# Encoder layer on eight cores: part of four norms' outputs moved from VectorE to GpSimd and ScalarE, and another order of the first loads, the first norm and its banks

## What was changed

Six outputs of norms (2, 0) and (3, 0) (j = 10 to 15, in `wout`) and eight of norms (3, 2) and (3, 3) (j = 8 to 15, in `ple`) are made in two steps: GpSimd multiplies `h` by `rstd` into `hrs`, and ScalarE scales that by the gain into `xn`. VectorE makes the others in fewer beats and builds the difference tiles earlier (the first at beat 14 of `wout`, or one in each of beats 12 to 15 of `ple`). At the start the second slab of x is issued only when the last part of the first has landed, the first weight goes ahead of it, and the second slab's norm of (0, 0) is made in one go, its eight sums behind the first group of matmuls. Groups 0, 1 and 2 of the plain thirds write bank pairs 0, 2 and 4 instead of 0, 2 and 0, and the pairs after them change parity. The bias tables and pass 1's x are issued at other units of the stream. Further hunks put the new counts of outputs into waits.

```diff
@@ -71,6 +71,8 @@
     ple(NPASS - 1, (NPASS - 1, 3))
 
 
+SECOND_X = (12, 13, 15, 16, 18, 19, 21, 22)
+
 BY_CHUNK = [(m, s) for m in range(8) for s in range(2)]
 BY_SLAB = [(m, s) for s in range(2) for m in range(8)]
 BARE = ((0, 0), (NPASS - 1, 3))
@@ -81,6 +83,8 @@
 CHUNKWISE = tuple((n, 0) for n in range(1, NPASS)) + ((0, 2), (NPASS - 1, 2))
 
 LAST_SUMS = {4: (0, 1), 5: (2,), 6: (3, 4), 7: (5,), 8: (6,), 9: (7,), 13: (8,), 14: (9, 10), 15: (11, 12)}
+
+ASIDE = {(2, 0): range(10, 16), (3, 0): range(10, 16), (3, 2): range(8, 16), (3, 3): range(8, 16)}
 
 EARLY = {(1, 0, 2): (1, 1), (0, 1, 2): (0, 3), (1, 1, 2): (1, 3), (2, 1, 2): (2, 3)}
 
@@ -168,10 +172,16 @@
     return base + (j + 1) % 3, base + (j + 2) % 3, base + j % 3
 
 
+def gate_bank(i):
+
+    return 2 * i if i < 3 else 2 * ((i - 1) % 2)
+
+
 def down_banks(n, w, T):
 
     if (n, w, T) not in WINO:
-        return (0, 1, 2, 3)
+        last = gate_bank(plain_before(n, w, T) + 2 * nch_of(T) - 1)
+        return (2 - last, 3 - last, last, last + 1)
     other = 3 * (1 - wino_set(n, w, T, nch_of(T) - 1))
     kb, ka, kd = wino_banks(n, w, T, nch_of(T) - 1)
     return ka, other, other + 1, other + 2, kd, kb
@@ -519,6 +531,21 @@
 
     def norm_at(n, gi, s):
         return NORMS.index((n, gi)) * 2 + s
+
+    def xn_until(n, gi, s, k):
+
+        own = [j for j in range(8 * s + k) if j not in ASIDE.get((n, gi), ())]
+        return sum(16 - len(ASIDE.get(x, ())) for x in NORMS[:NORMS.index((n, gi))]) + len(own)
+
+    def xa_until(n, gi, j):
+
+        own = [i for i in range(j) if i in ASIDE.get((n, gi), ())]
+        return sum(len(ASIDE.get(x, ())) for x in NORMS[:NORMS.index((n, gi))]) + len(own)
+
+    def xn_before(n, gi, s):
+
+        a = NORMS.index((n, gi)) * 2 + s - 1
+        return xn_until(*NORMS[a // 2], a % 2, 0)
 
     def norm_ord(n, gi, j):
 
@@ -625,6 +652,7 @@
                          ).then_inc(s_x[0][k], 16)
             if k == 0:
                 sp.dma_start(out=gains[:, :], in_=gains_d).then_inc(s_gain, 16)
+        sp.wait_ge(s_x[0][6], 16)
         for k in range(0, 8, 2):
             sp.dma_start(out=h[0][:, k:k + 2, slab(1)], in_=x_d[0, :, k:k + 2, slab(1)]
                          ).then_inc(s_xs[k], 16)
@@ -642,12 +670,11 @@
                 sp.wait_ge(s_xn, 16)
             if U >= 3 and FIRST[U - 3]:
                 write_back(U - 3)
-            if 8 <= U < 24 and U % 2 == 0:
-                k = (U - 8) // 2
-                if k == 0:
-                    sp.wait_ge(s_xn, 16)
-                    sp.dma_start(out=biasA, in_=biasA_d).then_inc(s_bias, 16)
-                    sp.dma_start(out=biasB, in_=biasB_d).then_inc(s_bias, 16)
+            if U == 10:
+                sp.dma_start(out=biasA, in_=biasA_d).then_inc(s_bias, 16)
+                sp.dma_start(out=biasB, in_=biasB_d).then_inc(s_bias, 16)
+            if U in SECOND_X:
+                k = SECOND_X.index(U)
                 sp.dma_start(out=h[1][:, k, :], in_=x_d[1, :, k, :]).then_inc(s_x[1][k], 16)
         for k in range(8):
             sp.wait_ge(s_out[k], (NPASS + 1) * 16)
@@ -681,6 +708,16 @@
                 pool.wait_ge(s_nadd, nadd_at(n, gi, add_ord(n, gi, own) + 1))
             pool.tensor_tensor(out=(total(n, gi) if k == 7 else rstd)[s][:, :], in0=rstd[s][:, :],
                                in1=square_at(n, gi, j), op=ALU.add).then_inc(s_nadd, 1)
+
+        def by_rstd(n, gi, j):
+
+            s, k = j // 8, j % 8
+            i = xa_until(n, gi, j)
+            pool.wait_ge(s_rstd, norm_at(n, gi, s) + 1)
+            if i >= 2:
+                pool.wait_ge(s_xa, i - 1)
+            pool.tensor_tensor(out=hrs[i % 2][:, :], in0=h[n % 2][:, k, slab(s)], in1=rstd[s][:, :],
+                               op=ALU.mult).then_inc(s_xp, 1)
 
         def row_sums(f):
 
@@ -765,9 +802,19 @@
             if job and job[1] == 2:
                 for j in range(16):
                     add_square(job[0], job[1], j)
+            if job and job in ASIDE and job[1] == 0:
+                pool.wait_ge(s_y, job[0] * 16)
+                for j in ASIDE[job]:
+                    by_rstd(job[0], job[1], j)
 
         def ple(n, job):
             ahead(n, "pe")
+            if job and job in ASIDE:
+                pool.wait_ge(s_y, NPASS * 16)
+                pool.wait_ge(s_act, ffn_at(*FFNS[-1]) * 44 + (44 if job == (NPASS - 1, 3) else 0))
+                ahead(n, "pg", 3)
+                for j in ASIDE[job]:
+                    by_rstd(job[0], job[1], j)
             for oc, (k, s) in enumerate(ple_order(n)):
                 ahead(n, "pg", k // 2)
                 pool_wait = n * 16 + oc + 1
@@ -780,6 +827,8 @@
                     pool.dma_start(out=out_d[n, :, k, :], in_=h[n % 2][:, k, :]).then_inc(s_out[k], 16)
 
         pool.wait_ge(s_x[0][4], 16)
+        casts_until(0)
+        pool.wait_ge(s_xs[0], 16)
         casts_until(1)
         pool.wait_ge(s_xs[4], 16)
         casts_until(NSLOT - 1)
@@ -829,20 +878,20 @@
                 r = unit(n, "gu", w, c)[:, :].rearrange("p (a k n) -> p a k n", a=2, k=8)
                 i = plain_before(n, w, T) + g
                 for e in range(2):
-                    b = take(2 * (g % 2) + e, s_act if e else s_wg,
+                    b = take(gate_bank(i) + e, s_act if e else s_wg,
                              q * 44 + c0 * 2 + g + 1 if e else i + 1)
                     for k in range(8):
                         if c == 0 and e == 0:
-                            pe.wait_ge(s_xn, norm_at(n, 2 * w, s) * 8 + k + 1)
+                            pe.wait_ge(s_xn, xn_until(n, 2 * w, s, k + 1))
                         mm = pe.matmul(b, lhsT=r[:, e, k, :], rhs=xn[n % 2][:, k, slab(s)],
                                        start=(k == 0), stop=(k == 7))
                     mm.then_inc(s_gu, 1)
                     if att is not None:
                         attend(att, beat)
                         beat += 1
-                    if job == (0, 0):
-                        for j in share(2 * g + e - 1, 3, 8):
-                            bare_sum(0, 0, 8 + j)
+                    if job == (0, 0) and g == 0 and e == 0:
+                        for j in range(8, 16):
+                            bare_sum(0, 0, j)
             banks = down_banks(n, w, T)
             ahead = 4 if (n, w, T) in WINO else 0
             for d, (m, s) in enumerate(down_order(n, w, T)[:ahead]):
@@ -1077,7 +1126,10 @@
                 b = take(2 * (oc % 3), s_pth, a + 1)
                 for k in range(8):
                     if m == 0:
-                        pe.wait_ge(s_xn, norm_at(n, 3, s) * 8 + k + 1)
+                        if 8 * s + k in ASIDE.get((n, 3), ()):
+                            pe.wait_ge(s_xa, xa_until(n, 3, 8 * s + k + 1))
+                        else:
+                            pe.wait_ge(s_xn, xn_until(n, 3, s, k + 1))
                     mm = pe.matmul(b, lhsT=r[:, m % 2, k, :], rhs=xn[n % 2][:, k, slab(s)],
                                    start=(k == 0), stop=(k == 7))
                 mm.then_inc(s_pl, 1)
@@ -1121,7 +1173,7 @@
                     act.wait_ge(s_nsum, nsum_at(n, gi, j - NSQ))
                 out = bare_square(j)
             elif k == 0:
-                act.wait_ge(s_xn, (norm_at(n, gi, s) - 1) * 8)
+                act.wait_ge(s_xn, xn_before(n, gi, s))
                 out = rstd[s][:, :]
             else:
                 i = add_ord(n, gi, j)
@@ -1135,11 +1187,19 @@
                     act.wait_ge(s_nadd, nadd_at(n, gi, i - NP + 1))
             act.activation(out=out, in_=h[n % 2][:, k, slab(s)], func=AF.Square).then_inc(s_sq, 1)
 
+        def by_gain(n, gi, j):
+
+            s, k = j // 8, j % 8
+            i = xa_until(n, gi, j)
+            act.wait_ge(s_xp, i + 1)
+            act.activation(out=xn[n % 2][:, k, slab(s)], in_=hrs[i % 2][:, :], func=AF.Copy,
+                           scale=gains[:, gi * 8 + k:gi * 8 + k + 1]).then_inc(s_xa, 1)
+
         def norm_ln(n, gi, s):
             a = norm_at(n, gi, s)
             act.wait_ge(s_nsum, nsum_at(n, gi, 8 * s + 7 if (n, gi) in BARE else s))
             if a >= 2:
-                act.wait_ge(s_xn, (a - 1) * 8)
+                act.wait_ge(s_xn, xn_before(n, gi, s))
             act.activation(out=rstd[s][:, :], in_=ps[6 + s], func=AF.Ln, bias=EPS,
                            scale=1.0 / D).then_inc(s_ln, 1)
 
@@ -1174,13 +1234,13 @@
                            func=AF.Exp).then_inc(s_E, 1)
 
         def half_tanh(i):
-            act.activation(out=take_th(i % 2, s_wg, i + 1), in_=ps[2 * (i % 2)], func=AF.Tanh,
+            act.activation(out=take_th(i % 2, s_wg, i + 1), in_=ps[gate_bank(i)], func=AF.Tanh,
                            scale=0.5).then_inc(s_th, 1)
 
         def sigmoid_by_exp(i, g):
 
             t = take_th(i % 2, s_wg, i + 1)
-            act.activation(out=t, in_=ps[2 * (i % 2)], func=AF.Exp, scale=-1.0).then_inc(s_sg, 1)
```

(50 more changed lines are left out.)

## The program it belongs to

```python
# x (16, 2048, 1024) f32, one layer, D_FF 2816
def rms_norm(x, gain):
    y = x * rsqrt(mean(x * x, axis=-1, keepdims=True) + 1e-6)
    return y * gain
def swiglu_ffn(x, w_gu, w_down):
    g, u = split(x @ w_gu, 2, axis=-1)
    return (silu(g) * u) @ w_down

h = x
h = h + 0.5 * swiglu_ffn(rms_norm(h, ffn1_norm), ffn1_w_gu, ffn1_w_down)      # norm 0
u = rms_norm(h, mix_norm)                                                      # norm 1
qa, ka, va, qb, kb, vb = split(u @ w_in, ...)       # per-head rms_norm of q and k
ya = chunk attention of 8 heads over own + 8 previous chunks of 64, relative bias
yb = chunk attention of 8 query heads on 2 kv heads, 2 previous chunks, ALiBi, sinks
ga, gb = split(sigmoid(u @ w_gate), 2, axis=-1)
h = h + (ga * (ya @ w_proj_a) + gb * (yb @ w_proj_b)) @ w_out
h = h + 0.5 * swiglu_ffn(rms_norm(h, ffn2_norm), ffn2_w_gu, ffn2_w_down)      # norm 2
h = h + sigmoid(rms_norm(h, ple_norm) @ w_ple_gate) * (p @ w_ple_proj)        # norm 3
```

## Where the time went without the edit

| | us |
|---|---|
| median of 3 runs (each of them) | 2972.24 (2863.66, 3031.72, 2972.24) |
| profiled execution: time, span | 2863.83, 2862.8 |
| TensorE busy | 2795.9 (98%) |
| VectorE busy | 1576.9 (55%) |
| ScalarE busy | 1313.2 (46%) |
| GpSimd busy | 506.2 (18%) |
| chain that ended last, TensorE's share | 87% |

### Its profile

One profiled execution on the slowest core, in us unless ns is written; L12 is line 12 of the kernel. 1 busy time (PEld: TensorE's weight loads), 2 busy tenths in 40 slices (PEclk: granted clock), 3 DMA queues, 4 the chain that ended last, 5 costly groups with the idle time before them and its releaser, 6 DMA issues.

```text
span 2862.8 us, 49208 instructions; the slowest of 8 cores (2858.9 to 2862.8 us)
## 1 busy us (share of the span) xinstructions
PE 2795.9 (98%) x14060; PEld 1268.6 (44%) x14332; DVE 1576.9 (55%) x2589; ACT 1313.2 (46%) x2103; POOL 506.2 (18%) x479
## 2 busy tenths in 40 slices
PE   6999999999999999999999999999999999999998
PEld 2444454444544444444445444444444444444443
DVE  3446646654466666665563545566555355647455
ACT  3122366642765553343347665344335667433323
POOL 0012200432031331320020032131011123220001
PEclk9999999999999999999999999999999999999999
DMA  8973743365286766444442112534443211225443
GB/s 201 227 169 103 178 103 112 114 152 133 56 203 142 173 165 180 137 148 133 142 139 82 60 60 67 193 117 135 146 143 101 74 60 60 75 82 179 138 140 103
DMA packets 101484, 366.56 MB, mean 128 GB/s; under 512 B 11760, under 2 KB 11760, under 8 KB 100976
## 3 DMA queue, kind: packets, MB, share of 16 engines
q1 hardware_dynamic: 79360, 284.22, 30.2%
q0 software_dynamic: 21872, 79.18, 14.6%
HBM read 325.61 MB, written 91.75 MB: 146 GB/s over the span
## 4 chain that ended last, share of the span: by engine, by line
PE 87%; ACT 5%; issue 4%; DVE 2%; DMA 1%; POOL 0%; ACTq 0%; DVEq 0%; SPq 0%; another core or an unknown queue 0%; POOLq 0%
PE ps L837 23%; PE ps L867 19%; PE ps L1042 7%; PE ps L1065 4%; PE ps L1081 3%; PE ps L1050 3%; PE ps L921 2%; PE ps L933 2%; PE ps L916 2%; PE ps L909 2%; PE ps L928 2%; PE ps L984 2%; PE ps L902 2%; PE ps L970 2%; PE ps L855 2%
## 5 line engine op out<-in xcount | busy, mean ns | idle before, releaser
L837 PE MATMUL ps<-sb_xn,sb_ring 128*128 128x512 bf16 x2929 | 673.1, 381 | 20.0 <-DMA sb_ring<-w 7.5
L867 PE MATMUL ps<-sb_act,sb_ring 128*128 128x512 bf16 x2464 | 556.8, 379 | 5.8 <-issue 3.2
L837 PEld LDWEIGHTS ps<-sb_xn,sb_ring 128*128 128x128 bf16 x3008 | 283.4, 98 | 369.4 <-issue 50.7
L1536 DVE SCALAR_TENSOR_TENSOR sb_h<-ps,sb_h 128x512 f32<-128x512 f32 x384 | 261.3, 689 | 261.9 <-PE ps L867 257.7
L867 PEld LDWEIGHTS ps<-sb_act,sb_ring 128*128 128x128 bf16 x2532 | 241.9, 98 | 295.2 <-issue 10.9
L1320 ACT ACTIVATE sb_P<-ps 128x1024 bf16<-128x1024 f32 (+1 forms) x208 | 207.1, 996 | 215.2 <-PE ps L984 205.6
L682 POOL TENSOR_TENSOR sb_rstd<-sb_rstd,sb_P 128x512 f32<-128x512 f32 x144 | 189.6, 1327 | 653.7 <-ACT sb_P L1136 651.2
L1042 PE MATMUL ps<-sb_xn,sb_ring 128*128 128x512 bf16 x1005 | 230.4, 379 | 2.0 <-ACT sb_th L1368 0.9
L1379 DVE SCALAR_TENSOR_TENSOR sb_xn<-sb_h,sb_gains,sb_rstd 128x512 bf16<-128x512 f32 x256 | 183.4, 743 | 26.9 <-ACT sb_rstd L1149 26.9
L958 PE MATMUL ps<-sb_xn,sb_ring 128*128 128x512 bf16 x816 | 194.4, 379 | 0.8
L1617 DVE SCALAR_TENSOR_TENSOR sb_tt<-sb_th,ps 128x512 f32<-128x512 f32 x128 | 87.7, 687 | 157.0 <-PE ps L1050 135.2
(11 more groups left out here) (120 smaller groups left out, 3850.9 us busy)
## 6 DMA issues: line engine op xcount, KB each, us to landing
sb_ring<-wb SPq DMA_DIRECT2D x379, 512.0 KB, 3.7
wb<-sb_ring SPq DMA_DIRECT2D x143, 512.0 KB, 5.8
sb_ring<-w POOLq DMA_DIRECT2D x99, 512.0 KB, 8.8
out<-sb_h POOLq DMA_DIRECT2D x24, 512.0 KB, 3.5
sb_h<-x SPq DMA_DIRECT2D x16, 512.0 KB, 11.7
sb_h<-x POOLq DMA_DIRECT2D x16, 512.0 KB, 6.9
out<-sb_h POOLq DMA_DIRECT2D x16, 256.0 KB, 2.3
sb_ring<-p POOLq DMA_DIRECT2D x4, 512.0 KB, 5.6
```

The lines of the kernel that those rows point to most:

```text
L837: mm = pe.matmul(b, lhsT=r[:, e, k, :], rhs=xn[n % 2][:, k, slab(s)], start=(k == 0), stop=(k == 7))
L867: mm = pe.matmul(b, lhsT=r[:, m % 2, c, :], rhs=act_b[:, 2 * c + s, :], start=(c == 0), stop=(c == nch - 1), skip_group_check=(d < ahead))
L1536: dve.scalar_tensor_tensor(out=h[n % 2][:, m, slab(s)], in0=ps[banks[d % len(banks)]], scalar=0.25 if plain else 0.5, in1=h[n % 2][:, m, s ...
```

## Expected

TensorE was taken to bound the kernel, busy 2795.9 of 2862.8 us, leaving about 67 us idle. From 2863.8 us, minus 6 (start), minus 5 (norms), plus 0.5 (new waits) gave about 2853 us, range 2842 to 2865.

## Timing with the edit

Run time stayed within half a per cent, down by 0.48%.

Run in turns with the kernel before, the changed kernel takes 0.9952 of its time (95% interval 0.9940 to 0.9964). From 2863.6 us, the median of before, that is 13.7 us less; the median after is 2850.5 us and the profiled execution took 2851.18 us.

A forecast was written before the change was run, and what follows sets the result against it.

The forecast's parts named there:

- 6 us from the start: Start of the kernel: earlier first weight about 3.5, later second slab may cost 2, norm waits of 4.7 go; sum 6 us.
- 5 us from the norms: Openings of the transformed thirds: 5.9 us of waits at three places, plus queue time, nearly all go; 5 us.
- 0.5 us given back: Whole kernel: new waits may cost 0.5 us.
- TensorE bounds the kernel, so only its idle time can be won: Whole kernel: TensorE is busy 2795.9 of 2862.8 us, so only about 67 us of idle time can be collected.
- The last projection gains nothing: Last projection: 4.3 of 5.4 us waited in the last 200 us is for VectorE's first slab; gain nothing.
- The differences for the transformed thirds come earlier: Openings of transformed thirds: with 6 or 8 of 16 outputs made elsewhere, nearly all waiting goes; 5 us.
- The first weight lands at about 16 us and that brings 3.5 us: Start: second slab held back, TensorE starts some 5 us earlier, but VectorE paces its first group, leaving about 3.5.
- The second slab's norm in one go takes away the 4.7 us of waiting: Start: ScalarE makes this norm without two table changes (1.28 us each) while TensorE works on 24 matmuls; 4.7 us go.
- the third pair of banks: Start: with it, TensorE is not held by the late gates during 24 matmuls; no size of its own.
- The way to the slower side: Projections: ScalarE's scalings hold its tanh behind GpSimd, gate banks stay full; three stages lose 20 us each, 2924 us.
- GpSimd's 128x512 product of two f32 tiles: Moved norm outputs: GpSimd needs 1.33 us for a tile, ScalarE about 0.6, both idle enough there.

## Afterwards

### Why the prediction came out close, and which steps of it were wrong

The forecast was 2853 us from a base of 2863.8: 6 us from the start, 5 us from the norms, 0.5 us given back. Measured were 13.7 us less, a ratio of 0.9952. **The main cause is the moved norm outputs: with them alone and the start as before the kernel ran at 0.9968 of the old time, 9.2 us less; with the start alone it ran at 0.9982, 5.2 us less.** The norms' 5 us were too small because the last projection, worth 4.8 us, was priced at nothing. The total was closer than its terms, in part by luck: within the start two wrong terms cancelled.

1. *TensorE bounds the kernel, so only its idle time can be won.* Right. The largest single waits that could be touched summed to 23.5 us before, and 13.7 us were won.

2. *The last projection gains nothing, since its wait is for the first slab, which VectorE still makes.* Wrong, and the costliest step. A total of 4.3 us for the last 200 us was read without looking at which group waited. Only 0.3 us of it was for the first slab; 4.0 us were waited by the group that first reads the second slab. VectorE made that slab's outputs between the two operations of each gate, one per 2.06 us, with TensorE waiting 1.7 us twice and shorter times beside, and running at half clock after it. TensorE's timeline before, and the stretch around it (core 2):

```profile
2817.58 0.38 PE L1081 MATMUL ps<-sb_xn,sb_ring 128*128 128x512 bf16 x1 [0.29 <-DVE sb_xn L1379]
...
2835.35 0.38 PE L1081 MATMUL ps<-sb_xn,sb_ring 128*128 128x512 bf16 x1 [0.34 <-DVE sb_xn L1379]
2837.40 0.38 PE L1081 MATMUL ps<-sb_xn,sb_ring 128*128 128x512 bf16 x1 [1.68 <-DVE sb_xn L1379]
2839.46 0.38 PE L1081 MATMUL ps<-sb_xn,sb_ring 128*128 128x512 bf16 x1 [1.68 <-DVE sb_xn L1379]
2840.12 0.58 PE L1081 MATMUL ps<-sb_xn,sb_ring 128*128 128x512 bf16 x1 [0.28 <-DVE sb_xn L1379]
```
```profile
2830.00:2850.00 20.00, 15.79 (x64) 6.55 (x63) 14.05 (x22) 3.72 (x7) 4.25 (x8) 0.91 0.27 100
```

With this one norm put back on VectorE, the last projection gained nothing over the kernel before; with it moved, 4.8 us, of which about 3 are waits and the rest clock (a mean granted clock of 0.91 over these 20 us loses up to 1.8 us; after, it is 1.00).

3. *The differences for the transformed thirds come earlier and the wait for them, 5.9 us, nearly all goes.* Right in kind: it is 0 after, and 6.0 us again with the outputs on VectorE. By the matmuls' starts the first two openings gave 1.5 us each, net of about 0.5 us lost right behind each. The third gave only 1.1 us in the mean over cores: the difference tiles, now made in the last beats of the projection before it, stand between VectorE's gate operations, and TensorE waits 3.3 us for the banks these free, against 1.5 us before. In the kernel after (core 2):

```profile
2585.68 1.22 DVE L1477 TENSOR_TENSOR sb_Q<-sb_xn,sb_Q 128x2048 bf16<-128x2048 bf16 x1
2586.81 0.68 DVE L1721 SCALAR_TENSOR_TENSOR sb_tt<-sb_th,ps 128x512 f32<-128x512 f32 x1
2587.75 1.02 PE L951 MATMUL ps<-sb_xn,sb_ring 128*128 128x512 bf16 x4 [1.78 <-DVE sb_tt L1721]
```

The forecast had 5 us for the three openings and 0.5 us for new waits in all; the openings gave about 4.1 us together, with these waits counted.

4. *The first weight lands at about 16 us and that brings 3.5 us.* Wrong in what it brings. TensorE's first group started at 16.1 to 19.1 us, by core, instead of 20.6 to 21.7, last on the slowest core. There the eight sums then waited 2.2 us for the held-back second slab, and on five of the eight cores the granted clock of 14 to 50 us was 0.91 or 0.95. With the old order of loads and all else changed, it was 1.00 on all eight, and the kernel ran at 0.9942, no slower than with the new order (0.9952; the intervals overlap).

5. *The second slab's norm in one go takes away the 4.7 us of waiting.* Right, and with the third pair of banks it is the whole of the start's gain. With the norm in three parts again, the kernel ran at 0.9979 and lost 7.7 us: TensorE waited 3.7 us for the outputs as before, and 5.2 us for the second weight, a wait that the sums had covered. The forecast took the third pair for a condition without a price; without it the third group waits 2.58 us for its bank (0.9958 against 0.9942 with it, both with the old loads). The start's 6 us were sized about right (5.2) by two wrong terms that cancelled: too much for the weight, too little for the rest.

6. *TensorE's clock stood in no term.* Before, it is granted at 0.91 over 14 to 50 us on every core (at most about 3.2 us lost), and it is lowered again near 2600 us (six cores) and 2840 us (all), each time behind a cluster of short waits. The Trainium skill, "TensorE: Matmul & The Clock Gate", section "What's actually happening", says that throttled is the default state and that activity releases the throttle; the traces agree, in that the stretches at half clock (eight matmuls in 3.42 us instead of 1.89) follow waits, and in the last projection went away with them: the clock of this stretch is 1.00 after. The 4.0 us of waiting there thus came with up to 1.8 us of clock. After, TensorE waits 1.8 and 1.5 us at the opening of the last transformed FFN on each of the six cores with full records; two of the eight cores have a lowered clock behind it, and one of them is the slowest (0.83 over 20 us, at most 3.4 us). The mean core's last matmul starts 15.0 us earlier than before, the slowest core's 10.9. One more price stood in no term: the first eight matmuls on the first weight take 3.57 us on the slowest core instead of 1.89, and 3.3 us or more with the old order of loads, where the granted clock of the stretch reads 1.00 on all cores. No run here explains that.

7. *The way to the slower side: ScalarE's ordered scalings hold its tanh back behind GpSimd.* Not seen as a stage lost. In the last projection ScalarE waited 0.28 to 0.86 us for GpSimd at some scalings (core 2), and TensorE 1.1 us once for ScalarE's last output.

### What to carry to other kernels

Before pricing a wait, open the timeline at the very group that waits: the total of a line says neither which tile nor whose order of work it is. On a bound engine that sits idle in short pieces, count the waits and the half-clock stretch behind them together, and read the granted clock of all cores, as one core that falls into it sets the time. Bringing one load forward is worth little if the engine then stops for the load that was pushed back: look where it would stop next, and at the slowest core, not at the mean.

### What the runs showed of the hardware beyond expectation

GpSimd's 128x512 product of two f32 tiles was forecast at 1.33 us. Where VectorE works beside it, it takes more. The 28 products of the kernel after (core 4; duration ns min/median/max), and the eight of the last projection on core 2, two while VectorE had next to nothing to do (2.49 us together) and six beside its gate operations (10.08 us):

```profile
L719 POOL TENSOR_TENSOR sb_hrs<-sb_h,sb_rstd x28: 1262/1712/1726, 1181.6 to 2826.5; 128x512 f32<-128x512 f32 x28
```
```profile
2808.52 2.49 POOL L719 TENSOR_TENSOR sb_hrs<-sb_h,sb_rstd 128x512 f32<-128x512 f32 x2 [34.19 <-ACT sb_rstd L1209]
2811.46 10.08 POOL L719 TENSOR_TENSOR sb_hrs<-sb_h,sb_rstd 128x512 f32<-128x512 f32 x6 [0.45 <-ACT sb_xn L1195]
```

VectorE's groups in the same stretch of core 2, 2808 to 2822 us (busy us, mean ns of one), and the first of them over the whole span (ns min/median/max):

```profile
L1725 DVE SCALAR_TENSOR_TENSOR sb_h<-sb_tt,sb_h 128x512 f32<-128x512 f32 x7 | 6.5, 925 | 0.7
L1721 DVE SCALAR_TENSOR_TENSOR sb_tt<-sb_th,ps 128x512 f32<-128x512 f32 x7 | 4.8, 679 | 3.0 <-ACT sb_th L1429 3.0
```
```profile
L1725 DVE SCALAR_TENSOR_TENSOR sb_h<-sb_tt,sb_h x64: 692/693/980, 1095.9 to 2839.8; 128x512 f32<-128x512 f32 x64
```

The operation with two inputs in SBUF goes from 693 to 925 ns, up to 980, while the one with an input in PSUM stays at 679. The Trainium skill, "SBUF — State Buffer", section "Who interferes with whom", says that a VectorE instruction with two SBUF inputs contends with a GpSimd instruction that reads SBUF, and one with at most one such input does not; the trace agrees with which of the two is slowed. The same section calls the shared port pair an exclusive lock; here the VectorE operation grew by 0.23 us in the mean and 0.29 at most, against the 1.7 us of the other, and the GpSimd one by some 0.43 (1.68 against 1.25), against VectorE's 0.7: neither was held up for a whole instruction of the other.

The start of the same program differs between cores by more than the whole of some terms: at matmul 80 the cores of the kernel after lie 4.3 to 9.5 us ahead of before, by when their loads landed and whether the clock was lowered. What decides which core's clock falls stays open.
